# Seven-part products for the FFN gate/up tiles and the merge gates of a hybrid mixer block, and the modulation rows moved behind the heads

### Which function is being tuned?

```python
mod = (silu(c) @ w_ada + b_ada)[:, None, :]              # (B,1,6D), D = 2048
sh1, sc1, gt1, sh2, sc2, gt2 = jnp.split(mod, 6, axis=-1)
h = rmsnorm(x, norm1_w) * (1.0 + sc1) + sh1
# hybrid mixer: 8 heads of HGRN2 (A) and 4 heads of GLA (B), chunkwise recurrences
proj = h @ w_in                                          # q, f, i, g, ..., ma, mb
...
merged = sigmoid(ma) * (y_a @ w_up_a) + sigmoid(mb) * (y_b @ w_up_b)   # ma, mb: (B,T,2048) each
x = x + gt1 * (merged @ w_o)
h = rmsnorm(x, norm2_w) * (1.0 + sc2) + sh2
gate, up = jnp.split(h @ w_ffn_in, 2, axis=-1)           # 5632 columns each
x = x + gt2 * ((silu(gate) * up) @ w_ffn_out)
out = rmsnorm(x, final_norm_w)
```

### What does the change do?

Twice 14 pairs of merge gates (blocks 2 to 15) and twice 41 pairs of FFN tiles (3 to 43) are computed by a Strassen scheme (Winograd's form). The two tiles of a pair are the block rows, the two halves of the 2048 inputs the inner blocks, and the two halves of 512 frames the block columns. The eight products of 8 matmuls become seven, P1 to P7. They need sums of weight quarters, S1 to S4 (bf16, 128x1024, for each pair), and sums of quarters of the hidden input, T1 to T4 (bf16, 128x4096, once in a merge and once in an FFN), all made by VectorE. The products go to four banks, some added to what stands there; VectorE adds them up (u2, u3, c22, c21, c12), and ScalarE copies P1 and applies the functions. The order on TensorE is P1, P6, P7, P2, P5, P4, P3.

The up products of the merge use banks 4 and 5, with evictions of 512 columns. All 16 modulation blocks after the first 8 stand in the heads of stage 0: one in each A head, two in each B head. In the FFN of stage 0 the squares of the next input go into their ring slot, one with each of the first 16 pairs, and its norming stands in the last quarter's w_ffn_out tiles. The diff, cut:

```diff
+ADA_SLOTS = (0, 8)
...
+        class Seven:
+
+
+
+            def __init__(self, base, off, tbase, toff, S, U2, U3):
+                self.B11, self.B12, self.B21, self.B22 = (quarter(base, off, q) for q in ((0, 0), (0, 1), (8, 0), (8, 1)))
+                self.W11, self.W12, self.W21, self.W22 = (wide(base, off, q) for q in ((0, 0), (0, 1), (8, 0), (8, 1)))
+                self.T = {}
+                self.WT = {}
+                for n, name in enumerate(('T2', 'T3', 'T4')):
+                    self.T[name] = lambda k, n=n: mem(tbase, toff + (n * 8 + k) * 1024, 512, BF16)
+                    self.WT[name] = mem(tbase, toff + n * 8192, 4096, BF16).rearrange("p (k t) -> p k t", t=512)
+                self.T['T1'] = self.B12
+                self.WT['T1'] = self.W12
+                self.S2, self.S3, self.S4 = S
+                self.U2, self.U3 = U2, U3
+        seven_m = Seven(R1b, 0, R23b, 58 * KB, [r23(82 * KB + n * 2048, 1024, BF16) for n in range(3)],
+                        [r23(90 * KB, 512, F32), r23(92 * KB, 512, F32)], r23(56 * KB, 512, F32))
+        seven_f = Seven(R23b, 0, R1b, 0, [r1(24 * KB + n * 2048, 1024, BF16) for n in range(3)],
+                        [r23(54 * KB, 512, F32), r23(56 * KB, 512, F32)], r23(90 * KB, 512, F32))
+        sgA = r23(92 * KB, 512, F32)
...
+        def pair_uses(p):
+            return 2 * (pd.n // 4) + min(max(pd.n % 4 - 2 * p, 0), 2)
+
+        seven_pair = Uses()
+
+        def seven_bank(key, which):
+
+            p = seven_pair.at.get(key, 0)
+            return bank(2 * p + which if which < 2 else 2 * (1 - p) + which - 2)
+
...
@@ -333,7 +377,12 @@
             e.wait_ge(wsem[i % NSLOT], 16 * (i // NSLOT + 1))
 
 
+        left = {}
+
         def wait_pair_free(e, u):
+            if pair_of(u) in left:
+                for c, k in left.pop(pair_of(u)):
+                    e.wait_ge(c.h, c.at(k))
             if u >= 4 and u % 2 == 0:
                 e.wait_ge(free_pd[pair_of(u)].h, 2 * (u // 4))
 
...
+        def pe_seven(e, key, prev, w1, w2, X, read_c, t1):
+
+
+            if prev is None:
+                seven_pair.at[key] = (pd.n % 4) // 2
+            else:
+                seven_pair.at[key] = seven_pair.at[prev]
+            p = seven_pair.at[key]
+            A, B, C, Dd = (seven_bank(key, n) for n in range(4))
+
+            def part(name, out, lhs, rhs, first):
+                for k in range(8):
+                    ins = e.matmul(out, lhs[:, k * 128:(k + 1) * 128], rhs(k), start=first and k == 0, stop=k == 7,
+                                   skip_group_check=not first)
+                ins.then_inc(product7.h, product7.up((key, name)))
+            wait_loaded(e, w1)
+            a1_, a2_ = slot_ap(w1, 1024), slot_ap(w1, 2048)[:, 1024:2048]
+            s1_, a22 = slot_ap(w2, 1024), slot_ap(w2, 2048)[:, 1024:2048]
+            if prev is None:
+                e.wait_ge(free_pd[p].h, pair_uses(p))
+            else:
+                e.wait_ge(act_seven.h, act_seven.at((prev, 'c11')))
+                e.wait_ge(dve_seven.h, dve_seven.at((prev, 'u2')))
+            part('P1', A, a1_, X.B11, True)
+            e.wait_ge(dve_sum.h, dve_sum.at((key, 'S2')))
+            part('P6', B, X.S2, X.T['T2'], True)
+            if prev is None:
+                e.wait_ge(free_pd[1 - p].h, pair_uses(1 - p))
+            else:
+                e.wait_ge(read_c.h, read_c.at((prev, 'c21')))
+            part('P7', C, X.S3, X.T['T3'], True)
+            e.wait_ge(act_seven.h, act_seven.at((key, 'p1')))
+            part('P2', A, a2_, X.B21, False)
+            if prev is not None:
+                e.wait_ge(act_seven.h, act_seven.at((prev, 'c12')))
+            elif t1:
+                e.wait_ge(dve_sum.h, dve_sum.at((key, 'T1')))
+            part('P5', Dd, s1_, X.T['T1'], True)
+            e.wait_ge(dve_seven.h, dve_seven.at((key, 'u3')))
+            part('P4', C, a22, X.T['T4'], False)
+            e.wait_ge(dve_seven.h, dve_seven.at((key, 'c22')))
+            e.wait_ge(dve_sum.h, dve_sum.at((key, 'S4')))
+            part('P3', Dd, X.S4, X.B22, False)
+            left[p] = [(act_seven, (key, 'c11')), (dve_seven, (key, 'u2'))]
+            left[1 - p] = [(read_c, (key, 'c21')), (act_seven, (key, 'c12'))]
+
+        def pe_up(e, name, s, fc, hf, chunks):
+            key = (name, s, fc, hf)
+            bank_use(4 + hf, key)
+            wait_bank_free(e, 4 + hf)
+            wait_loaded(e, (name, s, fc))
+            w = slot_ap((name, s, fc), 1024)
+            for kc in range(8):
+                ins = e.matmul(bank(4 + hf), w[:, kc * 128:(kc + 1) * 128], H(chunks[kc], hf), start=(kc == 0), stop=(kc == 7))
+            ins.then_inc(full[4 + hf].h, full[4 + hf].up(key))
 
...
@@ -520,50 +625,35 @@
                             pe_step(e, s, i - 1, step)
                     for step in OWN[kind].get(slot, ()):
                         pe_step(e, s, i, step)
-                    if s == 0 and i % 3 != 2:
-                        if slot == 0:
-                            pe_ada_pd(e, blk)
-                        elif slot == 1:
-                            pe_turn_pd(e, blk)
-                            blk += 1
-            return blk
-
...
-                    gate('mb', fc, hf)
-                turn = None
-                if s == 0 and blk < 24:
-                    turn = blk
-                    bank_use(B_S, ('ada', blk))
-                    wait_bank_free(e, B_S)
-                    pe_ada_row(e, blk, PBb[0:1, B_S * 512:B_S * 512 + 512], full[B_S], ('ada', blk))
-                    blk += 1
-                back(fc - 1, turn)
-            back(15, None)
+                pe_seven(e, ('m', s, fc), ('m', s, fc - 1) if fc > 2 else None, ('ma', s, fc), ('mb', s, fc), seven_m, act_seven, fc == 2)
+                if fc > 2:
+                    back(fc - 1)
+            back(15)
 
...
+            def add_input():
+                while todo:
+                    c = todo.pop()
+                    e.wait_ge(act_sq.h, act_sq.at(('n', c)))
+                    pe_squares(e, slot_ap(('x', s + 1, 0, c), 1024), B_S, ('n', c), c == 0, c == 15)
 
             def ahead():
                 for k in pull:
                     if k == 0:
                         wait_banks_67(e)
-                    if k <= 16 and todo:
-                        c = todo.pop()
-                        e.wait_ge(act_sq.h, act_sq.at(('n', c)))
-                        pe_squares(e, sqN, B_S, ('n', c), c == 0, c == 15)
+                    add_input()
                     if k < 16:
                         todo.append(k)
                     return
             for q in range(4):
                 for j in range(3 if q == 0 else 0, 11):
-                    for name in ('fg', 'fu'):
-                        for hf in range(2):
-                            pe_half(e, (name, s, q * 11 + j, hf), (name, s, q * 11 + j), h2, hf)
+                    jj = q * 11 + j
+                    pe_seven(e, ('f', s, jj), ('f', s, jj - 1) if j > 0 and jj > 3 else None, ('fg', s, jj), ('fu', s, jj), seven_f, dve_seven, jj == 3)
                     ahead()
                 for fc in range(16):
                     for hf in range(2):
-                        def part(kc, q=q):
-                            wait_evicted(e, ('fu', s, q * 11 + kc, 1))
-                        pe_half(e, ('fo', s, q, fc, hf), ('fo', s, q, fc), actT, hf, each=part if fc == 0 and hf == 0 else None)
+                        def hidden(kc, q=q, hf=hf):
+                            jj = q * 11 + kc
+                            if jj < 3:
+                                wait_evicted(e, ('fu', s, jj, hf))
+                            else:
+                                e.wait_ge(dve_seven.h, dve_seven.at((('f', s, jj), ('c21', 'out2')[hf])))
...
+            def gates7(fc):
+                X, key = seven_m, ('m', s, fc)
+                if fc > 3:
+                    e.wait_ge(dve_seven.h, dve_seven.at((('m', s, fc - 2), 'c12')))
+                elif fc == 2:
+                    e.wait_ge(dve_sum.h, dve_sum.at((key, 'T1')))
+                act_p1(e, key, X.U2[fc % 2])
+                e.wait_ge(product7.h, product7.at((key, 'P2')))
+                if fc >= 3:
+                    e.wait_ge(dve_mg.h, dve_mg.at(('mg', s, fc - 3)))
+                e.activation(out=plain('ma', 0, fc), in_=seven_bank(key, 0), func=AF.Sigmoid).then_inc(act_seven.h, act_seven.up((key, 'c11')))
+                e.wait_ge(dve_seven.h, dve_seven.at((key, 'c22')))
+                e.activation(out=plain('mb', 1, fc), in_=X.U3, func=AF.Sigmoid).then_inc(act_seven.h, act_seven.up((key, 'c22')))
+                e.wait_ge(dve_seven.h, dve_seven.at((key, 'c21')))
+                e.activation(out=plain('mb', 0, fc), in_=seven_bank(key, 2), func=AF.Sigmoid).then_inc(act_seven.h, act_seven.up((key, 'c21')))
+                e.wait_ge(dve_seven.h, dve_seven.at((key, 'c12')))
```

(266 more changed lines are left out.)

100 lines of the change are left out of this document (49 added, 51 removed).

### What does the profiler show before the change?

How to read it: one execution, slowest core, us unless ns; L and a number is a source line. 1 busy time by engine, 2 the same in 40 slices (tenths; PEclk the granted TensorE clock), 3 DMA queues, 4 the chain that set the end, 5 groups by cost and what they waited for, 6 DMA issues and landing times.

```text
span 3992.1 us, 48003 instructions; the slowest of 8 cores (3958.1 to 3992.1 us)
## 1 busy us (share of the span) xinstructions
PE 3842.9 (96%) x18720; PEld 1760.5 (44%) x18720; DVE 1024.8 (26%) x1492; ACT 872.9 (22%) x1137; POOL 374.0 (9%) x712
## 2 busy tenths in 40 slices
PE   4699999999999999999999999999999999999996
PEld 1244444444444444444444444444444444444443
DVE  0244454111230212202024455421123020201113
ACT  1244455210141111000012455521114000000001
POOL 1000010111001111101000000001100010100000
PEclk9699999999999999999998899999999999999998
DMA  9665464896635665645446333354464354544544
GB/s 200 100 107 98 82 101 80 154 145 105 127 61 111 114 116 114 102 68 86 75 74 138 54 69 65 64 114 78 71 129 74 65 87 73 77 79 65 88 65 110
DMA packets 114009, 377.42 MB, mean 95 GB/s; under 512 B 12784, under 2 KB 13296, under 8 KB 113792
## 3 DMA queue, kind: packets, MB, share of 16 engines
q0 software_dynamic: 101952, 331.76, 49.9%
q1 hardware_dynamic: 11840, 42.60, 3.6%
HBM read 672.46 MB, written 16.78 MB: 173 GB/s over the span
## 4 chain that ended last, share of the span: by engine, by line
PE 94%; DMA 3%; DVE 1%; issue 1%; ACT 1%; POOL 0%; DVEq 0%; ACTq 0%; POOLq 0%
PE PB L352 88%; DMA WR<-w_ada_l 3%; PE PB L366 2%; PE PB L358 1%; PE PB L422 1%; PE PB L463 0%; PE PB L376 0%; PE PB L493 0%; PE PB L399 0%; PE PB L482 0%; DVE R L1210 0%; PE PB L477 0%; DVE R L1231 0%; PE PB L448 0%; PE PB L414 0%
## 5 line engine op out<-in xcount | busy, mean ns | idle before, releaser
L352 PE MATMUL PB<-R,WR 128*128 128x512 bf16 x16128 | 3569.5, 382 | 17.1 <-DVE CS L957 9.0
L352 PEld LDWEIGHTS PB<-R,WR 128*128 128x128 bf16 x16128 | 1575.7, 98 | 1922.2 <-issue 124.9
L1172 DVE TENSOR_TENSOR R<-PB,R 128x1024 bf16<-128x1024 f32 x82 | 100.4, 1224 | 1026.3 <-PE PB L352 1026.3
L873 ACT ACTIVATE R<-PB 128x1024 f32<-128x1024 f32 x82 | 84.0, 1024 | 1207.2 <-PE PB L352 1207.2
L1203 DVE SCALAR_TENSOR_TENSOR R<-PB,CS,R 128x1024 f32<-128x1024 f32 x128 | 164.3, 1284 | 451.6 <-PE PB L352 451.6
L1125 DVE TENSOR_TENSOR R<-PB,R 128x1024 f32<-128x1024 f32 x64 | 78.4, 1225 | 530.4 <-PE PB L352 530.4
L677 ACT ACTIVATE R<-PB 128x512 bf16<-128x512 f32 (+1 forms) x204 | 121.3, 595 | 319.2 <-PE PB L352 318.7
L1264 POOL DMA_DIRECT2D WR<-w_in_l x176 | 92.9, 531 | 992.8 <-PE PB L352 962.6
L820 ACT ACTIVATE R<-PB 128x1024 f32<-128x1024 f32 x64 | 65.6, 1024 | 536.6 <-PE PB L352 536.5
L1264 POOL DMA_DIRECT2D WR<-w_fi_l x176 | 92.9, 528 | 950.0 <-PE PB L352 906.7
L366 PE MATMUL PB<-WR,CS 128*1 128x512 bf16 x384 | 109.2, 437 | 69.4 <-DMA WR<-w_ada_l 69.4
(11 more groups left out here) (102 smaller groups left out, 1418.3 us busy)
## 6 DMA issues: line engine op xcount, KB each, us to landing
WR<-w_in_l POOLq DMA_DIRECT2D x176, 512.0 KB, 5.7
WR<-w_fi_l POOLq DMA_DIRECT2D x176, 512.0 KB, 5.4
WR<-w_ada_l POOLq DMA_DIRECT2D x96, 512.0 KB, 17.1
WR<-w_fo_l POOLq DMA_DIRECT2D x128, 352.0 KB, 4.3
R<-xT SPq DMA_DIRECT2D x48, 512.0 KB, 21.9
WR<-w_o_l POOLq DMA_DIRECT2D x32, 512.0 KB, 5.6
WR<-xT POOLq DMA_DIRECT2D x32, 512.0 KB, 5.1
outT<-R SPq DMA_DIRECT2D x32, 512.0 KB, 6.8
```

Of the source, the lines that this page charges most:

```text
L352: ins = e.matmul(out, w[:, kc * 128:(kc + 1) * 128], H(chunks[kc], hf), start=(kc == 0), stop=(kc == nk - 1))
L873: e.activation(out=sg, in_=pd_ap(key, 1024), func=AF.Silu).then_inc(read_of(key).h, read_of(key).up(by=2))
L1172: e.tensor_tensor(out=actT[j % 11], in0=pd_ap(key, 1024), in1=sg, op=ALU.mult).then_inc(read_of(key).h, read_of(key).up(by=2))
```

### How fast was the old version?

| | |
|---|---|
| time, median of 3 runs | 3970.17 us (3970.01 to 3971.43) |
| profiled execution | 3993.13 us, slowest core's span 3992.1 us |
| PE busy | 96% |
| DVE, ACT, POOL busy | 26%, 22%, 9% |
| granted TensorE clock by core | 0.973 to 0.985 |
| DMA packets of the weight queue | 49.9% of the 16 engines' time |

### What did the forecast say?

The prediction took the kernel to be bound by TensorE and summed its terms as 3970 - 190 + 12 + 27 + 10 + 17 + 5 + 8 = 3859 us, with a range of 3820 to 3915.

### Did it help?

Change in run time: -4.0%.

| | before | after |
|---|---|---|
| time, slowest core | 3970.2 us (median) | 3811 us (3809.15 and 3813.53) |
| ratio | | 0.9599, 95% interval 0.9571 to 0.9627 |
| span of core 5 in the profiled execution | 3965.8 us at clock 0.985 | 3800.1 us at clock 0.985 |

The change makes the kernel 159 us faster, 4.0%.

What follows compares the result with a forecast made beforehand.

Steps and rivals of the forecast that it cites:

- the 880 matmuls that are gone: Merge and FFN pairs: 8 of 64 matmuls fewer in each of 110 pairs, at 0.2156 us each, 190 us less.
- the price of a bf16 sum: VectorE's sums of two bf16 SBUF operands: no faster than fp32, about 1.22 us for an S, 4.4 for a T.
- steady FFN pairs, c22 just in time: FFN pairs: c22 ends near 10.3 us, P3 wants to start at 10.35; 0.15 us for each of 82 pairs, 12 us.
- starts of the two merges: Merge starts: VectorE needs about 29 us against 16 us of TensorE, so 13 us idle, twice, 27 us.
- starts of the two FFNs: FFN starts: VectorE's first sums overlap better than at the merge; 5 us lost twice, 10 us.
- late weights while the next input loads: 17 pairs that load the next input: tiles issued at a pair's end, read some 7 us later; about 1 us each, 17 us.
- end of the norming in the last quarter: Last quarter: the norming put there ends late, costing 5 us.
- modulation loads behind the heads: Behind the B heads: denser modulation loads may cost 8 us.
- The strongest way to the other side: All 110 pairs: VectorE sums and late weights add over 2 us each, 220 us, about 4040 us; chance of slower 0.04.

### Why the direction was right and the time too long

The prediction said 3859 us with a range from 3820. The kernel took 3811 us, faster as forecast, 48 us below the point and 9 below the range.

**The main cause of the gain is the 880 matmuls that are gone.** 110 pairs of tiles need 56 matmuls in place of 64. In stretches before the change where TensorE never rests, a matmul takes 0.2156 us, so 880 of them are 190 us. With the missing eight computed again beside an otherwise unchanged kernel, it took 3982.6 us: 171 more than the 3811, and 12 above the 3970 of the kernel before. So the moved modulation and the new order of the loads brought no net gain. In the traces the span of core 5 falls by 165.7 us while its waits grow by 24.4, 190.1 us together. This term of the prediction was right.

**The step that failed is the price of a bf16 sum.** VectorE makes two kinds of sums of operands: S, over weights, 1024 columns, four for each pair, and T, over the hidden input, 4096 columns, four in each merge and each FFN. The prediction held that a sum of two bf16 operands in SBUF runs no faster than one in fp32, and so 1.22 us for an S and 4.4 us for a T. It took this from one row of the kernel before: an operation listed as bf16 from bf16 with 684 ns for 512 columns. That row names the type of the first operand. The source line says more: it multiplies decayed keys by `end.broadcast_to(...)`, where `end` is a slice of an fp32 array, repeated over the chunk. Operations whose two operands are both packed bf16 took 683 ns for 1024 columns and 2285 for 4096: (2285 - 683) / 3072 = 0.52 ns a column, where fp32 takes (1225 - 684) / 512 = 1.06. The Trainium skill says it in "VectorE: DVE Perf Modes", section "The perf-mode tier table": tensor_tensor reaches the double rate with bf16 in SBUF and the single rate with fp32, and this trace agrees for both. Whether the fp32 type or the repetition held the old row back was not separated.

With the sums made by another operation, which took 1.22 and 4.42 us for the same columns, and nothing else changed, the kernel took 3850.4 us, 39 of the 48 us that the prediction was too long. The sums over weights alone gave 15 us, those over the hidden input alone 13 to 19.

The terms, one by one (us, from the waits of TensorE on core 5, over those before; "slow sums" is the kernel with both kinds of sums at the price that the prediction assumed):

| term | predicted | measured | slow sums |
|---|---|---|---|
| matmuls | -190 | -190 | |
| steady FFN pairs, c22 just in time | 12 | 0 | 0 |
| starts of the two merges | 27 | 8.7 | 22.2 |
| starts of the two FFNs | 10 | 0 | 6.0 |
| late weights while the next input loads | 17 | 6.5 | 19.6 |
| end of the norming in the last quarter | 5 | 3.7 | 3.7 |
| modulation loads behind the heads | 8 | 5.3 | -2.9 |

The modulation row scatters: that wait goes from 66.4 to 71.4 us over the cores of the kernel before.

**That 39 of 48 us came back is in part luck.** At the assumed price the waits are 48.5 us above those of before, where the prediction had 79 us of costs. The span of core 5 with slow sums is 122.8 us below before, so 67 us of the 190 are gone, and some 18 of them are no waits. Most are matmuls that ran slower, 14 us more of TensorE's busy time than with fast sums. For these the prediction had no term; its terms were some 30 us too large even at its own price, and the missing one hid more than half of that.

- Steady pairs: c22, the sum that has to be read out of its bank before the pair's last product, P3, goes there, was to end just when P3 wants to start. Even with slow sums it ended 0.5 us before that. The prediction summed seven listed durations to 6.4 us and added waits, so that c22 ended 6.85 us after P6. In the timeline with slow sums the first of the seven starts 0.28 us after P6 (by 0.2156 us a matmul), and from its start to c22's end it is 6.09 us. The listed durations of operations that need nothing from one another overlap by 0.08 or 0.09 us each.
- Merge starts: the four T, three S and the evictions do end after TensorE's 16 us, as argued, but at 2.28 us a T instead of 4.4. TensorE waited 2.7 us for the S before P6 and 1.7 us for evictions in the first merge. The mechanism was right, its size followed from the wrong rate.
- Late weights: the mechanism is real. Weights for the pair after next are issued when a slot falls free at the end of a pair, and VectorE reads them 7 us later, long before TensorE needs them. VectorE waited 28 us for them and passed on 6.5. With slow sums over weights this grew to 17.8 us, close to the 17 predicted; with eight more matmuls in each pair it vanished on this core.
- The strongest way to the other side (more than 2 us a pair from VectorE and late weights, 4040 us) did not come near: the seven-part products waited 12.1 us in 110 pairs.

The gain read from core 5 is 166 us and from the slowest of the eight cores 159. Where all eight cores have a clock of 0.976 or more, the cores of one execution differ by 7 to 17 us, and the median core of the dies at 0.974 or more goes from 3962 to 3803 us, 159 less: the 7 us more of core 5 are scatter between cores.

### What carries over to other kernels?

Price a new VectorE operation from a row with the same types and layout of both operands; the listed type is the first operand's, so look up the source line before a row is called a counterexample. For a chain of operations, take the distance between their starts in a timeline, not the sum of their durations, and look apart at those that need the result of the one before (0.78 us here, against 0.60). This kernel, which TensorE bounds, gave back the whole time of the matmuls taken away, less the waits at the places where the sums first have to be made and where operands are now read earlier than the matmul needs them. When a run meant to restore an assumed price lands near the predicted time, compare its terms too, not only its sum.

### What did the runs show of the hardware?

Some short waits cost more than they last. After the 2.7 us wait at the merge start the granted clock is half for a while (stretches of core 5 after: length, busy by engine, PEclk, DMA share, GB/s):

```profile
767.00:775.00 8.00, 5.34 (x24) 2.28 (x24) 7.03 (x8) 0.60 (x1) 1.05 (x2) 1.00 0.54 78
775.00:779.30 4.30, 3.45 (x9) 1.30 (x10) 0.69 (x1) 0.00 (x0) 0.00 (x0) 0.62 0.30 59
779.30:785.00 5.70, 5.70 (x27) 2.55 (x26) 3.49 (x6) 0.60 (x1) 0.00 (x0) 0.99 0.00 0
```

The mean clock of the middle stretch is 0.62, so most of it ran at the level of 1.2 GHz and not of 2.4, and 16 matmuls there take 5.30 us in the timeline instead of 3.62: 1.7 us on top of the 2.7. Other waits cost nothing beyond their length. The eleven of 1.2 to 2.1 us before P3 with slow sums over weights were each followed by 8 matmuls in 1.89 us, full speed. With all sums slow, two of almost the same length went different ways (core 5, start us, us, idle before):

```profile
1259.19 2.96 PE L416 MATMUL PB<-R 128*128 128x512 bf16 x8 [2.14 <-DVE R L1274]
...
1459.33 1.89 PE L416 MATMUL PB<-R 128*128 128x512 bf16 x8 [2.19 <-DVE R L1274]
```

In that kernel, where the waits were up to 4.3 us, TensorE's waits rose by 24 us (141.8 to 165.9 on core 5), while the span rose by 43; 10 of the rest is in L416 itself, whose second group went from 607.3 to 617.0 us busy for the same 2640 matmuls. "TensorE: Matmul & The Clock Gate" of the Trainium skill, Part 1, states that the half rate is the default and activity lifts it; the half clock after the 2.7 us wait agrees.
